# Stick-breaking attention with a running sum carried in one row, and plain fp32 scores in two array halves

## The edit

The second product with `rest` is gone. The running sum of a head is instead added by VectorE, as one row of 512 columns on one partition, from row 0 of the PSUM accumulator into row 64 of the next block's softplus, and the triangle's column and row for that place carry it into every key's sum. So that row 64 is free to do so, keys 64 and 127 of each block change places by small GpSimd copies when a pair's keys and values have been loaded. Scores and triangle are plain fp32 products, each in two halves of 64 output partitions (the scores' halves also with 64 contraction rows each, on opposite corners of the array); there are no high and low halves and no VectorE or ScalarE work that makes them. On blocks that cross the diagonal a pair of small products adds -1e30 to the barred scores in PSUM, where GpSimd masked softplus and weights before. Queries and keys have two buffers, and the ring of weights has six in place of four.

```diff
--- before.py
+++ after.py
...
 TURNS = 3
+K_HIGH, K_LOW = HD, P - 1
+BARRED = -1.0e30
...
+A_RING = 6
...
+    above = {t: u for group in of_group.values() for h in range(2)
+             for u, t in zip(group[h::2], group[2 + h::2])}
...
-        q2, k2, vt = start.q2, start.k2, start.vt
-        qh, ql = m.sb("qh", [P, 2, SEQ], F32R), m.sb("ql", [P, 2, SEQ], F32R)
-        ks = m.sb("ks", [P, 2, KEYS], F32R)
+        q2, k2, vt = [start.q2, m.sb("q2_odd", [P, 2, SEQ])], [start.k2, m.sb("k2_odd", [P, 2, KEYS])], start.vt
+        parked = m.sb("parked", [P, 3, BLOCKS])
         v = [m.sb(f"v{s}", [P, BLOCKS, P]) for s in range(2)]
-        tri = m.sb("tri", [P, P])
-        rest = m.sb("rest", [P, P])
-        tri_r, rest_r = m.sb("tri_r", [P, P], F32R), m.sb("rest_r", [P, P], F32R)
+        tri, barred = m.sb("tri", [P, P]), m.sb("barred", [P, P])
         z = [m.sb(f"z{i}", [P, SBW]) for i in range(5)]
         w = [m.sb(f"w{i}", [P, SBW]) for i in range(3)]
-        wn = [m.sb(f"wn{h}", [P, P]) for h in range(2)]
-        wsh = [m.sb(f"wsh{i}", [P, SBW], F32R) for i in range(3)]
-        wsl = [m.sb(f"wsl{i}", [P, SBW], F32R) for i in range(3)]
-        a = [m.sb(f"a{i}", [P, SBW]) for i in range(4)]
+        a = [m.sb(f"a{i}", [P, SBW]) for i in range(A_RING)]
...
-                sp.wait_ge(qk_low, 2 * (split_no(i - 1, p) + 1))
-                start.load_part(sp, i, p, start.qk_loaded[p])
+                if i > 1:
+                    z_done.wait(sp, pair_end[i - 2])
+                start.load_part(sp, i, p, start.qk_loaded[p], (q2[i % 2], k2[i % 2]))
...
+            for s in range(2):
+                pool.wait_ge(stored[s], 16 * (IN_TILES // 2))
+            for t in (k2[0][:, :, 0:LEAD], k2[1][:, :, 0:LEAD], vt[:, 0:LEAD], parked[:, :, 0:1], barred[:, :]):
                 pool.memset(t, 0.0).then_inc(zeroed, 1)
-            for t in (tri, rest):
-                pool.memset(t[:, :], 1.0).then_inc(zeroed, 1)
+            pool.memset(tri[:, :], 1.0).then_inc(zeroed, 1)
             pool.wait_ge(zeroed, ZEROED)
-            pool.affine_select(out=tri[:, :], in_=tri[:, :], compare_op=ALU.is_ge, fill=0.0, base=0,
+            upper = slice(0, K_LOW)
+            pool.affine_select(out=tri[upper, :], in_=tri[upper, :], compare_op=ALU.is_ge, fill=0.0, base=0,
                                pattern=[[-1, P]], channel_multiplier=1).then_inc(tri_set, 1)
-            pool.affine_select(out=rest[:, :], in_=rest[:, :], compare_op=ALU.is_gt, fill=0.0, base=0,
+            pool.affine_select(out=barred[upper, :], in_=barred[upper, :], compare_op=ALU.is_gt, fill=BARRED, base=0,
                                pattern=[[1, P]], channel_multiplier=-1).then_inc(tri_set, 1)
             pool.wait_ge(tri_set, 2)
-            pool.tensor_copy(tri_r[:, :], tri[:, :]).then_inc(tri_set, 1)
-            pool.tensor_copy(rest_r[:, :], rest[:, :]).then_inc(tri_set, 1)
-
-            def before_diagonal(columns, marks):
-                part = columns[:, 0:P]
-                pool.affine_select(out=part, in_=part, compare_op=ALU.is_gt, fill=0.0, base=0,
-                                   pattern=[[1, P]], channel_multiplier=-1).then_inc(marks.sem, 1)
-
-            for now in range(N + SB_LAG):
-                t = now - 5
-                if is_task(t) and at(t).diag:
-                    weights.wait(pool, t)
-                    before_diagonal(a[t % 4][:, at(t).off:], weights_masked)
-                t = now - 1
-                if is_task(t):
-                    if at(t).diag:
-                        soft.wait(pool, t)
-                        before_diagonal(soft_of(t), soft_masked)
+            middle, low = slice(K_HIGH, K_LOW), slice(0, K_HIGH + 1)
+            pool.affine_select(out=tri[:, middle], in_=tri[:, middle], compare_op=ALU.is_ge, fill=0.0, base=K_LOW - 1,
+                               pattern=[[0, K_LOW - K_HIGH]], channel_multiplier=-1).then_inc(tri_set, 1)
+            pool.affine_select(out=barred[:, low], in_=barred[:, low], compare_op=ALU.is_ge, fill=BARRED, base=K_LOW - 1,
+                               pattern=[[0, K_HIGH + 1]], channel_multiplier=-1).then_inc(tri_set, 1)
+            pool.wait_ge(tri_set, 4)
+            pool.memset(tri[:, K_HIGH:K_HIGH + 1], 0.0).then_inc(tri_set, 1)
+            pool.wait_ge(tri_set, 5)
+            pool.memset(tri[K_HIGH:, K_LOW:], 1.0).then_inc(tri_set, 1)
+            pool.wait_ge(tri_set, 6)
+            pool.memset(tri[K_HIGH:K_HIGH + 1, :], 1.0).then_inc(tri_set, 1)
+            pool.wait_ge(tri_set, 7)
+            pool.memset(barred[K_HIGH:K_HIGH + 1, :], BARRED).then_inc(tri_set, 1)
+            pool.wait_ge(tri_set, 8)
+
+            def swap_part(i, p):
+                start.wait_part(pool, i, p)
+                blocks = slice(k_part(p).start // P, k_part(p).stop // P)
+                key = k2[i % 2][:, :, :].rearrange("p h (b n) -> p h b n", n=P)
+                column = lambda n: key[:, :, blocks, n]
+                spare = parked[:, 0:2, blocks]
+                inner = slice(1 if p else 0, None)
+                pool.tensor_copy(spare[:, :, inner], column(K_HIGH)[:, :, inner]).then_inc(parts_turned, 1)
+                pool.wait_ge(parts_turned, 2 * (PARTS * i + p) + 1)
+                pool.tensor_copy(column(K_HIGH), column(K_LOW)).then_inc(parts_turned, 1)
+                pool.wait_ge(parts_turned, 2 * (PARTS * i + p) + 2)
+                pool.tensor_copy(column(K_LOW), spare).then_inc(parts_ready, 1)
+
+            def swap_values(i):
+                start.wait_values(pool, i)
+                value = vt[:, :].rearrange("p (b n) -> p b n", n=P)
+                column = lambda n: value[:, :, n]
+                pool.tensor_copy(parked[:, 2, 1:], column(K_HIGH)[:, 1:]).then_inc(values_turned, 1)
+                pool.wait_ge(values_turned, 2 * i + 1)
+                pool.tensor_copy(column(K_HIGH), column(K_LOW)).then_inc(values_turned, 1)
+                pool.wait_ge(values_turned, 2 * i + 2)
+                pool.tensor_copy(column(K_LOW), parked[:, 2, :]).then_inc(values_ready, 1)
+
+            for i in range(PAIRS):
+                if i < 2:
+                    swap_values(i)
+                swap_part(i, 0)
+                if i >= 2:
+                    swap_values(i)
+                swap_part(i, 1)
...
-            def low_q(i, p):
-                dve.wait_ge(qk_high, 2 * split_no(i, p) + 1)
-                dve.tensor_tensor(ql[:, :, q_part(p)], q2[:, :, q_part(p)], qh[:, :, q_part(p)].bitcast(F32),
-                                  ALU.subtract).then_inc(qk_low, 1)
-
-            def low_k(i, p):
-                dve.wait_ge(qk_high, 2 * split_no(i, p) + 2)
-                low = ks[HD:P, :, k_part(p)]
-                dve.tensor_tensor(low, k2[HD:P, :, k_part(p)], low.bitcast(F32), ALU.subtract).then_inc(qk_low, 1)
-
             def sticks():
                 dve.wait_ge(zeroed, ZEROED)
-                low_q(0, 0)
-                low_k(0, 0)
                 for now in range(N + SB_LAG + 1):
-                    t = now - 3
+                    t = now - 4
                     if is_task(t):
-                        soft_high.wait(dve, t)
-                        if at(t).narrow:
-                            dve.sem_inc(soft_low.sem, 1)
-                        else:
-                            high, low = wsh[t % 3][:, at(t).off:], wsl[t % 3][:, at(t).off:]
-                            dve.tensor_tensor(low, soft_of(t), high.bitcast(F32), ALU.subtract).then_inc(soft_low.sem, 1)
+                        off = at(t).off
+                        tri_done.wait(dve, t)
+                        pv_done.wait(dve, t - A_RING + (is_task(t - A_RING) and not at(t - A_RING).h))
+                        dve.tensor_tensor(a[t % A_RING][:, off:], z[t % 5][:, off:], cbs[at(t).h][:, off:], ALU.subtract).then_inc(exponent.sem, 1)
                     yield
                     t = now - 1
                     if is_task(t):
                         off = at(t).off
                         z_copied.wait(dve, t)
-                        soft_low.wait(dve, t - 3)
+                        tri_done.wait(dve, t - 3)
                         dve.tensor_scalar(w[t % 3][:, off:], z[t % 5][:, off:], SB_CLAMP, None, ALU.min).then_inc(clamped.sem, 1)
-                    t = now - 2
-                    if is_task(t):
-                        ln_done.wait(dve, t)
-                        if at(t).narrow:
-                            rest_done.wait(dve, t - 4)
-                        dve.tensor_tensor(soft_of(t), z[t % 5][:, at(t).off:], w[t % 3][:, at(t).off:], ALU.max).then_inc(soft.sem, 1)
-                    yield
-                    t = now - 4
-                    if is_task(t):
-                        off = at(t).off
-                        tri_done.wait(dve, t)
-                        pv_done.wait(dve, t - 4)
```

(131 more changed lines are left out.)

## The program it belongs to

```python
def stick_breaking_group(q, k, v, out_gain):
    # A[t,s] = beta[t,s] * prod_{s<j<t}(1 - beta[t,j]), s < t, beta = sigmoid(q_t.k_s / sqrt(d))
    ...
    for q0, q1 in bounds:
        qb, kb, vb = qh[:, :, q0:q1], kh[:, :, :q1], vh[:, :, :q1]
        z = jnp.einsum('bhqd,bhkd->bhqk', qb, kb) * scale
        ...
        mask = s_idx[None, :] < t_idx[:, None]
        log_beta = jax.nn.log_sigmoid(z)
        log_1m = jnp.where(mask, log_beta - z, 0.0)
        log_a = log_beta + lax.cumsum(log_1m, axis=3, reverse=True) - log_1m
        A = jnp.where(mask, jnp.exp(log_a), 0.0)
        outs.append(jnp.einsum('bhqk,bhkd->bhqd', A, vb))
```

## The kernel as it stood

| | kernel before |
|---|---|
| median of 3 runs | 1549.82 us |
| the profiled execution's own time | 1546.43 us |
| its span | 1544.7 us |
| TensorE, VectorE, ScalarE, GpSimd busy over the span | 95%, 68%, 52%, 19% |
| the mixing stage ends, first product of the next stage on the chain of waits | 780.67 us |
| mean TensorE clock granted from 520 to 800 us, of full speed | 1.00 |

### Its profile

How to read it: one execution, slowest core, us unless ns; L and a number is a source line. 1 busy time by engine, 2 the same in 40 slices (tenths; PEclk the granted TensorE clock), 3 DMA queues, 4 the chain that set the end, 5 groups by cost and what they waited for, 6 DMA issues and landing times. The chain is left out here.

```text
span 1544.7 us, 36784 instructions
## 1 busy us (share of the span) xinstructions
PE 1463.2 (95%) x15392; PEld 1241.1 (80%) x15392; DVE 1048.0 (68%) x1530; ACT 806.3 (52%) x1396; POOL 300.7 (19%) x307
## 2 busy tenths in 40 slices
PE   6999999995998999999979998999999999999997
PEld 6999999994777777777758876888888888888886
DVE  6244435454978878889866769888888667555566
ACT  6254445353877777778665545333333343433352
POOL 6233425340101011010100000333332023200020
PEclk9999999996999999999999999999999999999999
DMA  4433562637423223221243475777777598775543
GB/s 184 140 127 119 193 223 88 228 115 213 126 47 91 55 51 86 61 51 27 95 97 109 137 238 180 235 257 258 259 260 247 201 343 305 286 264 193 191 164 136
DMA packets 120220, 258.06 MB, mean 167 GB/s; under 512 B 9200, under 2 KB 50288, under 8 KB 119808
## 3 DMA queue, kind: packets, MB, share of 16 engines
q1 hardware_dynamic: 115536, 239.33, 47.9%
q10 hardware_dynamic: 3744, 13.85, 2.3%
q0 software_dynamic: 784, 2.65, 0.7%
HBM read 167.67 MB, written 86.85 MB: 165 GB/s over the span
## 5 line engine op out<-in xcount | busy, mean ns | idle before, releaser
L2422 DVE TENSOR_TENSOR tail_tl<-tail_down_raw,tail_th 128x1024 fp32r<-128x1024 f32 x84 | 109.7, 1348 | 88.2 <-ACT tail_th L2104 88.1
L2104 ACT ACTIVATE tail_th<-tail_down_raw 128x1024 fp32r<-128x1024 f32 x84 | 84.4, 1052 | 130.8 <-PE tail_bank L2709 104.4
L2709 PE MATMUL tail_bank<-tail_th 128*128 128x512 f32 x336 | 131.1, 390 | 2.0 <-DVE tail_tl L2422 2.0
L2709 PE MATMUL tail_bank<-tail_th,tail_tl 128*128 128x512 f32 x336 | 131.0, 390 | 0.0
L2709 PE MATMUL tail_bank<-tail_tl,tail_th 128*128 128x512 f32 x336 | 130.7, 389 | 0.0
L689 PE MATMUL inproj_acc<-xn_xl,inproj_wh 128*128 128x348 f32 (+1 forms) x384 | 123.4, 321 | 0.0
L689 PE MATMUL inproj_acc<-xn_xh,inproj_wl 128*128 128x348 f32 (+1 forms) x384 | 123.2, 321 | 0.0
L689 PE MATMUL inproj_acc<-xn_xh,inproj_wh 128*128 128x348 f32 (+1 forms) x384 | 123.2, 321 | 0.0
L569 DVE TENSOR_TENSOR inproj_wl<-xn_raw,inproj_wh 128x1024 fp32r<-128x1024 f32 x27 | 34.7, 1286 | 94.6 <-ACT inproj_wh L445 94.6
L2639 PE MATMUL tail_bank<-tail_th,tail_ah 128*128 128x512 f32 x240 | 93.7, 390 | 1.7 <-ACT tail_p L2201 0.9
L2639 PE MATMUL tail_bank<-tail_tl,tail_ah 128*128 128x512 f32 x240 | 93.5, 390 | 0.0
(11 more groups left out here) (394 smaller groups left out, 4406.4 us busy)
## 6 DMA issues: line engine op xcount, KB each, us to landing
tail_down_raw<-u_scratch SPq DMA_DIRECT2D x56, 512.0 KB, 3.8
tail_raw<-in_w_up SPq DMA_DIRECT2D x32, 512.0 KB, 6.7
u_scratch<-tail_u_sums SPq DMA_DIRECT2D x16, 1024.0 KB, 5.6
tail_down_raw<-d_scratch SPq DMA_DIRECT2D x32, 512.0 KB, 4.5
xn_raw<-in_w_in SPq DMA_DIRECT2D x27, 512.0 KB, 4.8
p_scratch<-inproj_out ACTq DMA_DIRECT2D x26, 520.0 KB, 2.7
tail_w_quad<-in_w_down SPq DMA_DIRECT2D x12, 1024.0 KB, 9.2
d_scratch<-tail_w_quad SPq DMA_DIRECT2D x12, 1024.0 KB, 9.6
```

What stands on the lines that cost most here:

```text
L2104: act.activation(op_high[b][:, j, :], down_raw[c % len(down_raw)][:, j, :], ACT.Copy).then_inc(down_high, 1)
L2422: dve.tensor_tensor(op_low[b][:, j, :], down_raw[c % len(down_raw)][:, j, :], op_high[b][:, j, :].bitcast(F32), ALU.subtract).then_inc(dow ...
L2709: last = pe.matmul(downs[pass_of(c) % 2][o][:, :], u[:, own_tile], w[:, f * HALF:(f + 1) * HALF], start=(n == 0 and f == 0 and j == 0), st ...
```

## On the chip

The edit hardly moved the run time (+0.47%).

The changed kernel took 1554.89 us, the median of 20 runs, against 1549.09 us before: 1.0047 times as long by the ratio of the runs, 95% interval 1.0037 to 1.0058 (1.0037 by the two medians). It is slower by about half a per cent.

What follows compares the result with a forecast made beforehand. TensorE was taken as nearest to the mixing stage's bound; the removed product gives some 40 us, masks about eat up the plain products' saving, and about 35 us arrive: 1514 us, between 1490 and 1542.

Steps and rivals of the forecast that it cites:

- the price of a plain fp32 product: Mixing stage, TensorE: a plain product of 512 columns put at 0.45 us, about as much as the fp32r pair it replaces.
- scores and triangle save 5 to 15 us together: Mixing stage, TensorE: saving from plain products for pairs, which the mask products (48 pairs) about eat up.
- 27 + 16: Mixing stage, TensorE: gain from the removed second product, 48 full pairs 27 us and 48 narrower 16 us, some 40 us.
- the two halves run side by side: Mixing stage, TensorE: condition for the plain price, read from 648 products at 72 ns each where one lasts 280.
- freed TensorE time comes off the stage nearly whole: Mixing stage: engines run in order, so about 35 us of the 40 freed arrive.
- VectorE's relief: Mixing stage, VectorE: halves' work and query and key splits go, row addition of 0.68 us comes; 40 us less.
- The rival, that TensorE waits out the row in each step: Mixing stage: row wait in 96 steps loses 84 us for 40 saved, about 1594 us; slower overall given 0.16.

## Review

### Why the prediction was wrong

**The main cause.** The change put more work on TensorE, which sets the mixing stage, than it took away. Its busy time in the stage rose from 389.0 to 407.4 us, the stage ended 7.0 us later, and the kernel took 1554.89 us in place of 1549.09. Charged from its start to the next product's, the removed product had cost 46.4 us of TensorE's stage; in its place the triangle cost 33.2 us more in plain fp32 (88.9 against 55.7), the scores 13.5 more (67.0 against 53.5), and the mask products, new, 17.4. So the plain products alone used up what was saved, and the masks made the loss. Runs bear both out. With the triangle in one fp32r pass and the other engines' work left alone, TensorE was 35.5 us less busy and the kernel 18.1 us faster than the changed one, at 1536.76 us. Without the mask products it took 1547.26 us, as before the change.

**The step that failed** was the price of a plain fp32 product: "16 plain fp32 products of 512 columns took 7.13 us, 0.45 each". The row counts 16 records, and a plain fp32 product is two of them. The triangle's 112 tasks of two halves, 224 products, make 448 records, so the row, which belongs to eight products of the program (four tiles of `mixed_o` by two halves of the columns), gives 0.89 us each, and not 0.45. A plain product thus costs not one pair but well over one: scores and triangle of a full task that nothing interrupts take 0.96 + 1.01 = 1.97 us, where the three fp32r pairs of before took 1.58 us in one run. The prediction let scores and triangle save 5 to 15 us together; they cost 46.7 us more. The Trainium skill, FP8 and Floating Point Precision, section TensorE Precision Notes, says that true fp32 takes four passes through the array; the trace agrees: the scores' 0.96 us for 512 columns, at the clock granted in that stretch, 1.00 of 2.4 GHz, are 4.5 cycles a column with the start of the product counted in. By the prediction's own sum, with 0.89 for 0.45, the two products of the 64 full tasks cost 2 x 64 x (0.89 - 0.57) = 41 us more than their pairs. That is set against 43 us for the removed product (27 + 16, near the 46.4 found), and the masks tip it to slower.

**That the two halves run side by side** was right: a pair of halves takes 0.96 to 1.01 us, near the 0.89 of one product over the whole array and far from twice that, and the first records of the two halves start 0.01 us apart. The Trainium skill, TensorEngine Tiling (Array Packing), section Key Properties, says that tiles work independently and that changing the tiling mode drains the engine; the trace agrees with the first, as the halves overlap, and fits the second without proving it: an fp32r pair standing alone between products on parts of the array took 0.66 us, against 0.46 in the middle of a run of such pairs.

**That freed TensorE time comes off the stage nearly whole** ("about 35 us of the 40 arrive") was wrong by half in every run that freed some: 30.3 us gave 14.2 without the second product, 12.1 gave 6.4 without the masks, 35.5 gave 17.4 with the one-pass triangle. The rest turned into idle time of TensorE (16.1, 5.7 and 18.1 us), which waits in order for VectorE and ScalarE. The clock took a part besides, since the products that remain last longer at the lower level (an fp32r product 0.80 us, where the same took 0.50 us 3 us later at the higher one): over the stage 0.95 was granted without the second product against 0.97 before, and 0.96 with the one-pass triangle against 0.98 in the changed kernel, by estimate 0.02 of some 410 us, 8 us of full-speed time, in each. So more work went than the fall of busy time shows: the removed product had 46.4 us in the kernel before, and with it gone the scores' pairs beside it took 60.8 us in place of 53.5. The same exchange held the loss down: the change made TensorE 18.4 us busier, and its idle time fell by 11.4 us. Whether VectorE's relief did that, or the fuller TensorE alone, was not tested.

**VectorE's relief** was sized about right (40 us forecast, 49 measured; the row addition was priced at 0.68 us and took 0.679), but it was no gain of its own. With the row addition left out VectorE lost 55 us more, and the kernel was only 4.7 us faster than the changed one, at 1550.18 us.

**The rival, that TensorE waits out the row in each step**, came out slower as measured, but for the wrong reason: it named 84 us of waits, and the trace of after shows TensorE idle for the row 6.0 us in all.

**What stays open.** The split into scores and triangle is read from start times and not from undoing one at a time. With the scores alone back as an fp32r pair TensorE was as busy as with plain halves (406.0 us against 407.4), and the kernel took 1552.76 us, not told apart from the changed one: the pair cost 53.5 us in the order of work before and 65.5 in this one. It is cheap in a run of full-array products and loses its advantage alone between smaller tiles. That the change of tile form is what it loses it to was not tested by itself, and neither was the new order of TensorE's steps.

### What to carry to other kernels

Before pricing an operation by a row's count, divide the records by the products of the program: a plain fp32 product was two records and 0.89 us for 512 columns, where an fp32r pair was 0.46 to 0.57 us. Replacing three rounded pairs by two full-precision products was then no saving on TensorE; it could pay where the engine that made the halves sets the time, which no run here shows. A product's price also depends on its neighbours: the same pair took 0.46 us in a run of its own form and 0.66 us alone. And work taken from the engine that sets the time came off it by half here, the rest going into waits and a lower granted clock.

### What the runs showed of the hardware that was not expected

A VectorE addition on one partition of 512 columns took 679 ns, and one on 128 partitions of 512 columns 686 ns, both reading PSUM: the row saved nothing by being one row. The busy time of weight loads fell from 310.7 to 268.0 us in the stage while the stage became longer, so it did not show that TensorE had become more loaded.
